# First weight loads tied to parts of X, the first chunks run tile by tile, and the last norms scaled on three engines

## The diff under test

The change has five parts. The first gate and up weight loads wait for other parts of X: chunk 0 for the first half of tile 0 (before: for nothing), chunk 1 for its second half (before: for both halves), chunks 2 and 3 for tile 1 (before: tile 1 and tile 2). In the very first SwiGLU half, chunks 0 to 3 are loaded first and then run for tile 0, tile 1 and tile 2 in turn, instead of chunk by chunk over the three tiles. The squares of the second half in layer 0 get a lag of 6 us in the scheduler's model. The model has one transfer clock for each issuing engine instead of one for both, and a larger size for the loads of X. In the last four norm tiles, slices 5 to 7 are scaled by the gain on ScalarE and by the reciprocal root on GpSimd, out of an SBUF copy that ScalarE makes; VectorE scales slices 0 to 4 as before.

```diff
-        dma_free = x_free = 0.0
+        dma_free = {"sp": 0.0, "pool": 0.0}
+        x_free = 0.0
...
-                dma_free = max(dma_free, s + 1.5) + t.nbytes / 140e3
-                t.fin = dma_free + 1.5
+                dma_free[e] = max(dma_free[e], s + 1.5) + t.nbytes / 140e3
+                t.fin = dma_free[e] + 1.5
...
-  sem=xsem[i] if k0 == 0 else P.new_dma_sem(), nbytes=512 * (b1 - b0) * 128 * (k1 - k0) * 0.6, after=after)
+  sem=xsem[i] if k0 == 0 else P.new_dma_sem(), nbytes=512 * (b1 - b0) * 128 * (k1 - k0) * 0.72, after=after)
...
-        gate = {1: x0, 2: xa[0:1], 3: xa[1:2]}
+        gate = {0: x0[0:1], 1: x0[1:2], 2: xa[0:1], 3: xa[0:1]}
...
-        def norm_tile(b0, b1, gcol, dst, dres, cls=0, direct=False):
+        def norm_tile(b0, b1, gcol, dst, dres, cls=0, direct=False, lag=0.0, tail=False):
...
-   t_act(2 * NT), rd=[rX[b][k] ...], wr=[q], cls=cls)
+   t_act(2 * NT), rd=[rX[b][k] ...], wr=[q], cls=cls, lag=lag)
...
-            for k in range(8):
+            nd = 5 if tail else 8
+            if tail:
+                rr = pst.new()
+                for k in range(nd, 8):
+                    P.add("act", [lambda e, k=k: e.activation(out=xs(b0, b1, k), in_=xs(b0, b1, k), func=AF.Copy, scale=cv(gcol + k))],
+                          t_act(NT, 1), rd=[rcv], wr=[rX[b][k] for b in range(b0, b1)], cls=cls)
+                P.add("act", [lambda e: e.activation(out=stm[:, rr.i, 0:NT], in_=gb(h)[:, 0:NT], func=AF.Copy)],
+                      t_act(NT), rd=[h], wr=[rr], cls=cls)
+            for k in range(nd):
                 P.add("dve", [lambda e, k=k: e.scalar_tensor_tensor(out=dst(k), in0=xs(b0, b1, k), scalar=cv(gcol + k),
...
+            for k in range(nd, 8):
+                P.add("pool", [lambda e, k=k: e.tensor_tensor(out=xs(b0, b1, k), in0=xs(b0, b1, k), in1=tv(stm[:, rr.i, 0:NT]), op=ALU.mult)],
+                      t_pool(NT), rd=[rr], wr=[rX[b][k] for b in range(b0, b1)], cls=cls)
...
             for G in QUARTERS:
-                for j in range(G):
+                j0 = 0
+                if fid == 0 and hb0 == 0 and c0 == 0:
+                    j0 = NWS
+                    ws = [load_gu(j) for j in range(j0)]
+                    for (a0, a1) in tl:
+                        for j in range(j0):
+                            gate_up(ws[j], j, a0, a1)
+                for j in range(j0, G):
                     w = load_gu(c0 + j)
...
-            norm_half(SPLIT, NB, l * 24)
+            norm_half(SPLIT, NB, l * 24, lag=0.0 if l else 6.0)
```

More of the change, by code:

```diff
@@ L527, in square @@
                                                                 in_=X[:, b0:b1, 2 * i:2 * i + 2, :], func=AF.Square)],
-                      t_act(2 * NT), rd=[rX[b][k] for b in range(b0, b1) for k in (2 * i, 2 * i + 1)], wr=[q], cls=cls)
+                      t_act(2 * NT), rd=[rX[b][k] for b in range(b0, b1) for k in (2 * i, 2 * i + 1)], wr=[q], cls=cls, lag=lag)
                 return q
@@ L563, in norm_tile, with norm_half @@
                       t_dve(NT), rd=[h, rcv] + [rX[b][k] for b in range(b0, b1)], wr=dres(k), cls=cls)
-        def norm_half(b0, b1, gcol, direct=False):
+            for k in range(nd, 8):
+                P.add("pool", [lambda e, k=k: e.tensor_tensor(out=xs(b0, b1, k), in0=xs(b0, b1, k), in1=tv(stm[:, rr.i, 0:NT]), op=ALU.mult)],
+                      t_pool(NT), rd=[rr], wr=[rX[b][k] for b in range(b0, b1)], cls=cls)
+        def norm_half(b0, b1, gcol, direct=False, lag=0.0):
             for (a0, a1) in split_tiles(b0, b1):
                 norm_tile(a0, a1, gcol, lambda k, a0=a0, a1=a1: tv(H[:, k, a0 * 128:a1 * 128]),
-                          lambda k, a0=a0, a1=a1: [rH[b][k] for b in range(a0, a1)], direct=direct)
+                          lambda k, a0=a0, a1=a1: [rH[b][k] for b in range(a0, a1)], direct=direct, lag=lag)
         def ffn(fid, hb0, b0, b1, mode, tail=None):
@@ L934, in build_program, with final @@
         finals = []
-        def final(tl, direct=False):
+        def final(tl, tail=False):
             for (a0, a1) in tl:
                 t0, t1 = a0 * 128, a1 * 128
-                norm_tile(a0, a1, 48, lambda k, a0=a0, a1=a1: xs(a0, a1, k), lambda k, a0=a0, a1=a1: [rX[b][k] for b in range(a0, a1)], cls=0, direct=direct)
+                norm_tile(a0, a1, 48, lambda k, a0=a0, a1=a1: xs(a0, a1, k), lambda k, a0=a0, a1=a1: [rX[b][k] for b in range(a0, a1)], cls=0, direct=tail, tail=tail)
                 for k in range(0, 8, 4):
```

## What the kernel has to compute

```python
def rms_norm(x, g):
    y = xf * lax.rsqrt(jnp.mean(xf * xf, axis=-1, keepdims=True) + EPS)
    return (y * g).astype(x.dtype)

for l in range(DEPTH):                       # DEPTH = 2, x: (2, 8192, 1024) float32
    h = rms_norm(x, ffn1_norm[l])
    x = x + 0.5 * ((silu(h @ w_gate1[l]) * (h @ w_up1[l])) @ w_down1[l])   # D_FF = 2816
    h = rms_norm(x, mix_norm[l])
    z = h @ w_in[l]                          # 1024 -> 1536
    y = concat(sliding_window_attention(z), chunked_spatial_gating(z), multiscale_pool(z))
    x = x + y @ w_out[l]
    h = rms_norm(x, ffn2_norm[l])
    x = x + 0.5 * ((silu(h @ w_gate2[l]) * (h @ w_up2[l])) @ w_down2[l])
return rms_norm(x, final_norm)
```

## Baseline

| | us |
|---|---|
| median of 3 runs (lowest to highest) | 2437.16 (2431.37 to 2439.18) |
| profiled execution: time, span of the slowest core | 2430.33, 2428.8 |
| TensorE (PE) busy | 2344.6 (97%) |
| VectorE (DVE) busy | 1457.1 (60%) |
| ScalarE (ACT) busy | 800.9 (33%) |
| GpSimd (POOL) busy | 642.8 (26%) |
| granted TensorE clock, mean over the span, lowest to highest core | 0.991 to 0.994 |

### Its profile

The page is one execution under the profiler, slowest core; times in us unless marked ns, Lnnn a source line. Parts: engine busy times, 40 slices in busy tenths (PEclk is TensorE's granted clock), DMA queues, the critical chain, the costliest instruction groups (busy, mean ns, idle before and its releaser), DMA issues.

```text
span 2428.8 us, 48478 instructions; the slowest of 8 cores (2423.2 to 2428.8 us)
## 1 busy us (share of the span) xinstructions
PE 2344.6 (97%) x15664; PEld 1510.9 (62%) x15664; DVE 1457.1 (60%) x3095; ACT 800.9 (33%) x1809; POOL 642.8 (26%) x786
## 2 busy tenths in 40 slices
PE   5899999999999999999999999999999999989996
PEld 2566666666666666666666666666666777656664
DVE  4623365896666995833354337488656689573336
ACT  3311145442255443511131114643225634241112
POOL 1300132443123443400031013243312344340000
PEclk8999999999999999999999999999999999999998
DMA  8434435564445764444444444556444576354443
GB/s 210 78 62 66 68 64 85 82 95 80 66 64 88 102 98 72 72 72 68 67 70 78 76 71 70 81 84 97 75 68 64 87 104 105 54 126 72 66 70 95
DMA packets 145397, 198.75 MB, mean 82 GB/s; under 512 B 78080, under 2 KB 112000, under 8 KB 144512
## 3 DMA queue, kind: packets, MB, share of 16 engines
q0 software_dynamic: 66640, 159.93, 42.1%
q1 hardware_dynamic: 78512, 35.73, 7.0%
HBM read 329.83 MB, written 8.39 MB: 139 GB/s over the span
## 4 chain that ended last, share of the span: by engine, by line
PE 88%; issue 3%; POOL 2%; DVE 2%; DMA 2%; ACT 2%; DVEq 0%; SPq 0%; POOLq 0%; ACTq 0%
PE PS L468 88%; POOL s_accb L549 1%; DMA s_X<-xT 1%; DMA s_PTs<-s_Pm 1%; ACT s_sqb L526 1%; POOL s_sqb L552 0%; POOL s_accb L545 0%; DVE PS L559 0%; ACT L557 0%; ACT PS L557 0%; DVE s_stm L595 0%; DVE s_X L561 0%; DVE s_aT L598 0%; ACT s_stm L593 0%; DVE s_X L611 0%
## 5 line engine op out<-in xcount | busy, mean ns | idle before, releaser
L468 PE MATMUL PS<-s_H,s_FW 128*128 128x384 bf16 (+1 forms) x8448 | 1343.8, 318 | 13.7 <-DVE s_H L561 6.7
L468 PEld LDWEIGHTS PS<-s_H,s_FW 128*128 128x128 bf16 x8448 | 826.6, 98 | 484.6 <-issue 29.1
L468 PE MATMUL PS<-s_aT,s_FW 128*128 128x384 bf16 (+1 forms) x4264 | 672.3, 316 | 12.4 <-DVE s_X L611 6.5
L468 PEld LDWEIGHTS PS<-s_aT,s_FW 128*128 128x128 bf16 x4264 | 412.8, 98 | 246.6 <-issue 20.3
L598 DVE TENSOR_TENSOR s_aT<-s_stm,PS 128x384 bf16<-128x384 f32 x528 | 279.0, 529 | 474.4 <-PE PS L468 465.3
L611 DVE SCALAR_TENSOR_TENSOR s_X<-PS,s_X 128x384 f32<-128x384 f32 (+1 forms) x776 | 402.8, 529 | 165.3 <-PE PS L468 161.8
L590 ACT ACTIVATE s_stm<-PS 128x384 f32<-128x384 f32 (+1 forms) x264 | 127.0, 482 | 737.2 <-PE PS L468 733.4
L468 PE MATMUL PS<-s_H,s_MW 128*128 128x384 bf16 (+2 forms) x1632 | 253.7, 313 | 0.1
L627 POOL DMA_DIRECT2D s_FW<-wdn x128 | 93.5, 731 | 581.4 <-PE PS L468 560.5
L619 POOL DMA_DIRECT2D s_FW<-wgu x176 | 98.5, 560 | 527.1 <-PE PS L468 484.6
L593 ACT ACTIVATE s_stm<-PS 128x384 f32<-128x384 f32 (+1 forms) x264 | 122.0, 464 | 291.6 <-PE PS L468 261.3
(11 more groups left out here) (71 smaller groups left out, 1138.7 us busy)
## 6 DMA issues: line engine op xcount, KB each, us to landing
s_FW<-wgu POOLq DMA_DIRECT2D x176, 512.0 KB, 5.2
s_FW<-wdn POOLq DMA_DIRECT2D x64, 384.0 KB, 4.7
s_FW<-wdn POOLq DMA_DIRECT2D x64, 320.0 KB, 4.4
s_MW<-win POOLq DMA_DIRECT2D x24, 512.0 KB, 5.3
s_MW<-wout POOLq DMA_DIRECT2D x16, 512.0 KB, 5.9
s_X<-xT SPq DMA_DIRECT2D x5, 1536.0 KB, 19.4
out<-s_X SPq DMA_DIRECT2D x6, 768.0 KB, 4.4
out<-s_X SPq DMA_DIRECT2D x6, 512.0 KB, 6.0
```

Source lines behind the costliest of these rows:

```text
L468: return lambda e: e.matmul(out(), lhsT=lhsT(), rhs=rhs(), start=start, stop=stop)
```

## Measured

New time over old: 0.9903, so faster.

| | before | after |
|---|---|---|
| median of 4 runs, us | 2435.36 | 2413.24 |
| ratio after to before, 95% interval | | 0.9903 (0.9874 to 0.9932) |
| profiled execution, span of the slowest core | 2428.8 | 2414.2 |
| median span of its 8 cores | 2425.8 | 2405.4 |

The slowest core of the profiled execution, core 5, lost some 9 us more than the median core in the middle; in that stretch TensorE waited 5.2 us once for the transposed softmax weights (PTs).

A forecast was written before the change was run, and what follows sets the result against it. TensorE was taken to bound the kernel in the middle, but not where the change acts. Waits and earlier X 11, second half's sum 3, clock 1 and end 2 make 17 us: 2437 - 17 = 2420 us, range 2410 to 2430.

The forecast's parts named there:

- X lands sooner because the first weight load waits: At the start: weight chunk 0, delayed until half of tile 0's X is there, no longer competes; X lands some 3 us earlier.
- About 8 of the 9.1 us of waits behind the sums and for H go: TensorE at the start: with four tile 0 chunks first, waits of 4.4 us behind sums and 4.7 for H mostly go.
- 1 of clock: TensorE's 32 first products: 3 us of their 8.7 us are slow clock, of which 1 us comes back.
- Of the wait of 4.81 us for the second half's sum 3 go, by the lag: TensorE's wait for the second half's sum of squares: the lag moves those squares later, 3 of 4.81 us counted as gained.
- The end gains 2 us, as ScalarE and GpSimd take three eighths of the last scalings: VectorE's last 18 scalings, 6.93 us: 2.6 us go to ScalarE and GpSimd; 2 counted, with output transfers behind.
- The middle moves by a few us: Middle of the kernel: GpSimd's added multiplies and a reshuffled order can move the forecast time by a few us.
- The way to the other side, weights of chunks 1 to 3 late behind X: At the start: TensorE stands for late chunks as for H, second-half waits stay, only the end gains; about 2435 us.

## Looking back

### Why the prediction was right, and where its terms were off

The main cause of the gain (22.1 us by the medians, 20.5 between the median cores of the two profiled executions) is the order of work on TensorE in the first 100 us, and it has two halves of nearly one size. They are told apart by VectorE's writes of finished chunks: the 12th write ends the first four chunks for all three tiles, the 18th the first six. The first half, 9.3 us up to the 12th write, comes from running four chunks of tile 0 before tile 1, with X landing sooner. The second, 9.1 us from there to the 18th, comes from the scheduler's model: with one transfer clock for each queue it places the sums of squares of the second half of the blocks later in TensorE's fixed order, the second of them behind 288 products instead of 192, while its squares are ready at about the same time (77.4 us against 77.9). The 2,300 us behind stay as they were, and the end gives 1.7.

The time forecast was 2420 us, 17 us less than before, and the measured one is 2413.24. The parts that change the time were named rightly, but two terms were off in opposite directions: 12 us were counted for the first stage, where 9.3 came, and 3 for the second, where 9.1 came. That the sum still lies near is in part luck.

- **X lands sooner because the first weight load waits: right.** It was counted with 3 us; the second half of tile 0 was squared 2.94 us sooner (12.82 against 15.76 us). With the wait of chunk 0 alone taken out again, order unchanged, the 18th write came 2.5 us later and the span was 2.4 us longer: this gain reaches the end nearly whole.
- **About 8 of the 9.1 us of waits behind the sums and for H go: the sum was too high, and one of its two causes was credited wrongly.** The prediction counted 4.4 us for the first product being held up behind the sums of tiles 1 and 2, and 4.7 us for the waits for H, and gave both to running tile 0's chunks first. The first did shrink to 0.26 us and of the second 2.24 us are left, but with X's 3 and 1 of clock the prediction had 12 us up to the 12th write, and 9.3 came. Of the 1 us of clock about 0.6 came: the first 32 products take some 8.1 us instead of 8.7. The place of the first product is set by the scheduler's two clocks: with one clock put back for both queues it runs at 30.4 us instead of 24.5. And it is worth little by itself. That run reaches the 12th write at 62.8 us (63.5 with the change), while the kernel with only the old tile order put back has its first product at 24.3 us and the 12th write only at 74.8 (72.8 before the change), because behind its first 16 products TensorE waits 7.82 us for H, where the change waits 2.24, and some 3.7 us for squares. What counts is how much work stands ready for tile 0 while the others are normed.
- **Of the wait of 4.81 us for the second half's sum 3 go, by the lag: this is the term that was mis-sized, and its cause was wrong.** The stage from the 12th to the 18th write gained 9.1 us. The lag of 6 us does not bring it: without the lag the kernel has the ratio 0.9899 to the kernel before, against 0.9903, and the 18th write 0.6 us later. With one transfer clock instead of two, lag and larger X kept, that stage takes 33.0 us instead of 15.7 (24.8 before). The three edits to the model put alone into the kernel before (two clocks, larger X, lag) bring it to 15.1; two clocks without the larger X were not run. The size was wrong because the prediction took the longest wait and left out what hangs on it: two more waits of 0.81 and 0.76 us, and the 32 products after the wait at 0.236 us each instead of 0.164, which is 2.3 us more (the granted clock was 0.75 and 0.86 in these stretches and is 1.00 after the change). Together 4.81 + 0.81 + 0.76 + 2.3 = 8.7 of the 9.1.
- **The end gains 2 us, as ScalarE and GpSimd take three eighths of the last scalings: right, for the reason given.** The prediction took 2.6 us off VectorE and counted 2 of them, with the output transfers behind it. VectorE's end comes 3.9 us closer to the last down sum (22.7 - 18.8), of which the span sees 1.7 (20.5 - 18.8). The rest waits for output: on core 5 the transfers go on for 5.7 us after VectorE's last scaling, at up to 380 GB/s, where 3.7 us passed before. The new tail was not run by itself.
- **The middle moves by a few us: it did not, on the median core.** The gain is 18.4 us at the 18th write and 18.8 at the last down sum, the end of the last SwiGLU.
- **The way to the other side, weights of chunks 1 to 3 late behind X: it did not bind.** Between 20 and 105 us TensorE waited for no weight load with the change. Chunk 0 came close: with the lag alone taken out, the first product waited for it last and ran at 24.60 us on the slowest core; with the change it ran at 24.80 on the slowest core and waited for H last. So the first weights land just in time; a later gate was not tried.

The Trainium skill ("DMA: Bandwidth & Descriptors", Issuing engines are not separate DMA queues) says that transfers started from different engines run on the same 16 DMA engines and interleave. This case agrees: in the run without the lag chunk 0, issued on GpSimd's queue at 10.60 us while X was still loading on SyncE's, was what TensorE waited for until 24.60 us, 14 us later, where the median gate and up weight load of that run lands in 5.3. So by that rule two clocks in the model are no truer than one. The order they lead to is better here, which is shown; whether another model would find it too was not tried.

### What to carry to other kernels

Where a program fixes each engine's order ahead of time, a wait at the start is as often a question of what stands in front as of what comes late: count the ready work ahead of the waiting instruction in that order. An earlier first product was worth nothing here by itself; enough work for the tile that is ready was. And a wait is priced with what follows it, the slower products behind it included, and the parts of a change are taken apart singly before one of them gets the credit, since here the part that named the symptom (the lag of 6 us on the late squares) did nothing that could be measured.

### What was not expected of the hardware

- The first 16 products of the change take 0.34 us each (8 in 2.72 us at 24.80 and 8 in 2.74 at 27.95) and the next 32 take 0.168 (5.36 at 30.85): a ratio of two, as between the two levels of the clock (1.2 and 2.4 GHz), after TensorE had stood idle for 3.69 us with only a few sums before. Yet the granted clock of that stretch reads 1.00 in the profile:

```profile
24.00:32.00 8.00, 7.21 (x28) 3.61 (x29) 1.10 (x2) 2.68 (x3) 0.00 (x0) 1.00 0.99 170
```

The time of one product told the level here, the clock's column did not. The reason is a gap in the record: the first clock event in the trace of this core is the rise at 30.5 us, and the view counts the time before it as full clock. The Trainium skill ("TensorE: Matmul & The Clock Gate", Seeing it yourself) warns that clock events in a trace are not always reliable. Here the one event fits the products (0.34 us each before 30.5 us, 0.168 behind it); what misled was the stretch without one.
- GpSimd's multiplies of the tail (0.97 us for 384 elements, 2.92 us for three) ran beside VectorE's scalings without slowing them in this trace: one of 384 elements took 0.61 us before and 0.60 to 0.61 after.
